# Thin items in fp32 column strips, and a thin tail ahead of a full block, in a mixture of 32 experts

**Profile.** How to read it: one execution, slowest core, us unless ns; L and a number is a source line. 1 busy time by engine, 2 the same in 40 slices (tenths; PEclk the granted TensorE clock), 3 DMA queues, 4 the chain that set the end, 5 groups by cost and what they waited for, 6 DMA issues and landing times.

```text
span 2203.0 us, 33791 instructions
## 1 busy us (share of the span) xinstructions
PE 2117.9 (96%) x10634; PEld 1764.7 (80%) x10635; DVE 1572.3 (71%) x1687; ACT 1336.2 (61%) x1532; POOL 365.3 (17%) x317
## 2 busy tenths in 40 slices
PE   7999999897899999999999999999999999999995
PEld 5889867897678888888888888888888888888884
DVE  4321189676677679799769999986776898677756
ACT  5111179444556567587657878775655777565745
POOL 1000000033411112122202121221111212111201
PEclk9999989998899999999999999999999999999998
DMA  5121300434798679799959999998777999767955
GB/s 204 58 77 58 115 1 1 172 116 130 174 370 307 215 237 374 258 360 380 350 197 362 373 378 372 379 364 269 241 233 234 338 378 366 244 226 247 329 179 191
DMA packets 267046, 543.01 MB, mean 246 GB/s; under 512 B 14725, under 2 KB 31391, under 8 KB 266896
## 3 DMA queue, kind: packets, MB, share of 16 engines
q1 hardware_dynamic: 248896, 490.48, 62.6%
q0 software_dynamic: 18096, 51.82, 9.7%
HBM read 501.78 MB, written 42.78 MB: 247 GB/s over the span
## 4 chain that ended last, share of the span: by engine, by line
PE 92%; DVE 3%; issue 2%; DMA 2%; ACT 1%; POOL 0%; SPq 0%; ACTq 0%; POOLq 0%; DVEq 0%
PE ps L765 87%; PE ps L1005 2%; PE ps L1012 2%; PE ps L897 1%; DMA weight_ring<-in_final_norm_g 1%; DMA weight_ring<-in_w_mix_in 0%; DVE m_max L1499 0%; DVE work L1538 0%; ACT weight_ring L1324 0%; PE ps L952 0%; DVE work L1551 0%; DVE hT_lo L1453 0%; DMA work<-normed_rows,idx_far 0%; DVE weight_ring L1804 0%; DMA expert_lists<-pay,dest_i 0%
## 5 line engine op out<-in xcount | busy, mean ns | idle before, releaser
L765 PE MATMUL ps<-hT_hi,hT_lo 128*128 128x512 f32 (+1 forms) x4256 | 1387.0, 390 | 3.5 <-DVE hT_lo L1749 2.5
L765 PEld LDWEIGHTS ps<-hT_hi,hT_lo 128*128 128x128 f32 x4256 | 798.0, 189 | 171.1 <-issue 9.4
L1253 ACT ACTIVATE hT_hi<-weight_ring 128x2048 fp32r<-128x2048 f32 x417 | 785.6, 1912 | 180.9 <-PE ps L765 122.0
L1728 DVE TENSOR_TENSOR slots_between<-weight_ring,hT_hi 128x2048 fp32r<-128x2048 f32 x245 | 552.0, 2284 | 111.7 <-ACT hT_hi L1253 111.4
L765 PE MATMUL ps<-slots_between,hT_lo 128*128 128x512 f32 x1344 | 524.9, 391 | 0.0
L1728 DVE TENSOR_TENSOR w_lo<-weight_ring,hT_hi 128x2048 fp32r<-128x2048 f32 x140 | 319.8, 2284 | 35.6 <-ACT hT_hi L1253 35.6
L765 PE MATMUL ps<-w_lo,hT_lo 128*128 128x512 f32 (+1 forms) x896 | 336.2, 375 | 0.0
L765 PEld LDWEIGHTS ps<-slots_between,hT_lo 128*128 128x128 f32 x1344 | 253.3, 188 | 54.2
L765 PEld LDWEIGHTS ps<-w_lo,hT_lo 128*128 128x128 f32 x896 | 169.4, 189 | 27.4
L651 POOL DMA_INDIRECT residual_rows<-work,idx_now x47 | 116.3, 2474 | 373.9 <-ACT work L1314 252.8
L645 POOL DMA_INDIRECT work<-normed_rows,idx_far x49 | 70.9, 1447 | 526.4 <-PE ps L1005 412.8
(11 more groups left out here) (275 smaller groups left out, 2475.8 us busy)
## 6 DMA issues: line engine op xcount, KB each, us to landing
weight_ring<-in_w_gate_up SPq DMA_DIRECT2D x280, 1024.0 KB, 10.4
weight_ring<-in_w_down SPq DMA_DIRECT2D x140, 1024.0 KB, 9.4
weight_ring<-in_w_mix_in SPq DMA_DIRECT2D x10, 1024.0 KB, 9.8
weight_ring<-in_x SPq DMA_DIRECT2D x8, 512.0 KB, 9.6
weight_ring<-in_w_mix_out SPq DMA_DIRECT2D x4, 1024.0 KB, 7.8
work<-in_x SPq DMA_DIRECT2D x8, 512.0 KB
residual_rows<-work SPq DMA_DIRECT2D x8, 512.0 KB
normed_rows<-work SPq DMA_DIRECT2D x8, 512.0 KB
```

Source lines behind the costliest of these rows:

```text
L765: return pe.matmul(o, l, r, start=first, stop=last)
L1253: act.activation(w_high_part(u), ring[:, home(u), :], ACT.Copy).then_inc(s["w_high_made"], 1)
L1728: dve.tensor_tensor(w_low_part(u), ring[:, home(u), :], w_high_part(u).bitcast(f32), ALU.subtract)\
```

**Starting point.**

| what | value |
|---|---|
| time, median of 3 runs | 2203.67 us (2203.4 to 2204.79) |
| span of the profiled execution | 2203.0 us |
| TensorE busy | 2117.9 us, 96% |
| VectorE busy | 1572.3 us, 71% |
| ScalarE busy | 1336.2 us, 61% |
| GpSimd busy | 365.3 us, 17% |
| HBM read, written | 501.78 MB, 42.78 MB |
| chain that ended last | PE 92%, DVE 3%, issue 2%, DMA 2% |
| 1 MB weight issues for experts | 280 of gate and up, 140 of down |

**Reference program.**

```python
logits = h @ router_w + router_b
top_logit, top_idx = lax.top_k(logits, 4)
gates = softmax(top_logit)
# for every expert e, on the rows of h that chose it:
gu = xb @ w_gate_up[e] + b_gate_up[e]          # 1024 -> 2048
gate, up = jnp.split(gu, 2, axis=-1)
gate = jnp.minimum(gate, 7.0); up = jnp.clip(up, -7.0, 7.0)
act = (up + 1.0) * (gate * sigmoid(1.702 * gate))
y = act @ w_down[e] + b_down[e]                # 1024 -> 1024
x[token] += y * gates[token, e]
out = rmsnorm(x) * final_norm_g
```

**Modification.** An item of at most 64 tokens ("half"), or at most 32 ("quarter"), becomes a thin item. It multiplies the unsplit fp32 weights in the ring by unsplit rows; the 512 columns of an output are cut into 2 strips of 256 or 4 of 128, which go to different partitions of one PSUM bank. ScalarE and VectorE then split no weights for it. An expert of 129 to 192 tokens (but for expert 0) becomes two items: first a thin one with its tail, then a full block of 128. For the second of the two the DMA queue loads no weights. The table grows from 64 to 128 places and gets a fifth row, and its VectorE chain gets some 13 links more. Gathers and scatters of thin items take 64 rows, not 128.

```diff
+FOLDS = {"half": 2, "quarter": 4}
+THIN = SHORT + 2
...
         def by_size(eng, size, body):
             with eng.If(size < P + 2):
-                body(("full",))
+                with eng.If(size < THIN):
+                    with eng.If(size < P // 4 + 2):
+                        body(("quarter",))
+                    with eng.Else():
+                        body(("half",))
+                with eng.Else():
+                    body(("full",))
...
+                            same = sp.value_load(table[4:5, bass.ds(k + 2, 1)], min_val=0, max_val=1)
+                            with sp.If(same > 0):
+                                for u in range(SLOTS):
+                                    sp.wait_ge(s["w_used"], k * 12 + (HI_SLOTS + u + 1))
+                                    sp.sem_inc(s_w[home(u)], 16)
+                            with sp.Else():
+                                for u in range(SLOTS):
+                                    sp.wait_ge(s["w_used"], k * 12 + (HI_SLOTS + u + 1))
+                                    sp.dma_start(unit_slot(u), unit_source(e, u)).then_inc(s_w[home(u)], 16)
...
+            def use_thin(it, u, folds):
+                side, c, half = UNITS[u]
+                few, cols = P // folds, HALF // folds
+                bank = ps[:, out_bank(side, c, 0, ("full",)), :]
+                raw = ring[:, home(u), :].rearrange("p (k n) -> p k n", k=4)
+                rows = a_thin if side == "d" else x_thin
+                pe.wait_ge(s_w[home(u)], arrived(u, it))
...
+                        for j in range(folds):
+                            mm(bank[few * j:few * j + few, 0:cols], picked[:, 0:few].bitcast(f32), mem_r[:, at + cols * j:at + cols * j + cols].bitcast(f32),
+                               True, False)
+                for kk in range(4):
+                    k = 4 * half + kk
+                    for j in range(folds):
+                        last = mm(bank[few * j:few * j + few, 0:cols], rows[:, k, 0:few], raw[:, kk, cols * j:cols * j + cols],
+                                  side == "d" and k == 0, k == KD - 1)
+                last.then_inc(s["w_used"], 1)
...
+            def thin_item(it, size_next, folds):
+                for u in range(6):
+                    use_thin(it, u, folds)
+                pe.wait_ge(s["a_made"], it * 2 + 2)
+                turn_thin(0, folds)
+                for u in range(6, 8):
+                    use_thin(it, u, folds)
+                pe.wait_ge(s["a_high"], it * 2 + 1)
+                turn_next(it, size_next, 0)
+                for u in range(8, 10):
+                    use_thin(it, u, folds)
+                turn_next(it, size_next, 1)
+                pe.wait_ge(s["a_made"], it * 2 + 3)
+                turn_thin(1, folds)
+                for u in range(10, SLOTS):
+                    use_thin(it, u, folds)
...
+            def high_next(it, size_next, us):
+                def pass_over():
+                    act.wait_ge(s["w_high_made"], it * 12 + (12 + us[0]))
+                    act.sem_inc(s["w_high_made"], len(us))
+                if_thin(act, size_next, pass_over, lambda: [high_unit(it + 1, u) for u in us])
...
+            link(dve.tensor_scalar(tmp, cnt, float(P), None, ALU.is_gt))
+            link(dve.scalar_tensor_tensor(out=tmp, in0=cnt, scalar=float(P + SHORT), in1=tmp, op0=ALU.is_le, op1=ALU.mult))
+            link(dve.scalar_tensor_tensor(out=tmp, in0=iota_e[:, :], scalar=0.0, in1=tmp, op0=ALU.is_gt, op1=ALU.mult))
+            link(dve.tensor_tensor(nch, nch, tmp, ALU.add))
```

More of the change, by code:

```diff
@@ L57 @@
 GROUP = 4
-MAX_ITEMS = EXPERTS + S * TOPK // CAP
+MAX_ITEMS = EXPERTS + S * TOPK // P
 HI_SLOTS = 4
@@ L225, in hymba_kernel @@
         split = hT_lo_r[:, :, :].rearrange("p k t -> p (k t)")
+        x_thin, a_thin = (r[:, :].rearrange("p (k b s t) -> p k b s t", k=KD, b=BLOCKS, s=2)[:, :, 0, 0, 0:SHORT] for r in (r_v, r_bias))
         x_split = split[:, 0:4096].rearrange("p (k b s t) -> p k b s t", k=KD, b=BLOCKS, s=2)
@@ L293, in hymba_kernel @@
         iota_pi = sb("iota_pi", [P, 1], i32)
[L294 to L297, removed]
+        t32 = wk[:, 4, 0:256].rearrange("p (a e) -> p a e", e=EXPERTS)
+        t1 = sb("t1", [P, 16])
+        table_f = sb("table_f", [P, 5])
+        table = sb("table", [5, P], i32)
         idx_next = sb("idx_next", [P, BLOCKS, 2])
@@ L414, in by_second, with if_thin @@
                 without()
+        def if_thin(eng, size, body, otherwise):
+            with eng.If(size < THIN):
+                body()
+            with eng.Else():
+                otherwise()
         def rows_of(kind):
-            return slice(0, P if kind == "full" else SHORT)
+            return slice(0, P if kind == "full" else P // FOLDS.get(kind, 2))
         def out_bank(side, c, b, kinds):
@@ L559, in _ @@
                             e = sp.value_load(table[0:1, bass.ds(k + 2, 1)], min_val=0, max_val=EXPERTS - 1)
-                            for u in range(SLOTS):
-                                sp.wait_ge(s["w_used"], k * 12 + (HI_SLOTS + u + 1))
-                                sp.dma_start(unit_slot(u), unit_source(e, u)).then_inc(s_w[home(u)], 16)
+                            same = sp.value_load(table[4:5, bass.ds(k + 2, 1)], min_val=0, max_val=1)
[7 more added lines that the diff above has]
+                                    sp.dma_start(unit_slot(u), unit_source(e, u)).then_inc(s_w[home(u)], 16)
             k = last
@@ L708, in _ @@
                                 pool.sem_inc(s["pool_waited"], 1)
-                                gather(0)
+                                if_thin(pool, size_far, lambda: gather(0, "short"), lambda: gather(0))
                                 pool.wait_ge(s_xturned[1], it + 2)
@@ L717, in _ @@
                             pool.sem_inc(s["pool_waited"], 1)
-                            scatter(0)
+                            if_thin(pool, size_now, lambda: scatter(0, "short"), lambda: scatter(0))
                             by_second(pool, size_now, lambda kind: scatter(1, kind),
@@ L998, in _ @@
                     pe.wait_ge(s["tab_f"], 1)
-                    pe.transpose(ps[0:4, 6, 0:64], table_f[:, :], ident[0:64, 0:64]).then_inc(s["tab_ps"], 1)
+                    pe.transpose(ps[0:5, 6, 0:P], table_f[:, :], ident[:, :]).then_inc(s["tab_ps"], 1)
             pe.wait_ge(s["tab_made"], 1)
@@ L1013, in turn_a, with turn_thin @@
                 last.then_inc(s["a_turned"], 1)
+            def turn_thin(c, folds):
+                for m in range(4 // folds):
+                    last = pe.transpose(ps[:, turn_bank(c, 0), P * m:P * m + P], up_b[:, 0, P * m:P * m + P], ident[:, :])
+                last.then_inc(s["a_turned"], 1)
+            def use_thin(it, u, folds):
[5 more added lines that the diff above has]
+                pe.wait_ge(s_w[home(u)], arrived(u, it))
+                if side == "d":
+                    pe.wait_ge(s["a_high"], it * 2 + (half + 1))
+                    if half == 0:
+                        pe.wait_ge(s["y_made"], it * 2 + 1)
+                else:
+                    if u == 0:
+                        pe.wait_ge(s["picked"], it + 1)
+                        pe.wait_ge(s_xhigh[0], it + 1)
+                    if half == 0:
+                        pe.wait_ge(s["silu_made"] if side == "g" else s["up_read"], it * 2 + 1)
+                        if c == 1:
+                            pe.wait_ge(s["y_made"], it * 2 + 1)
+                        at = (D if side == "u" else 0) + HALF * c
+                        for j in range(folds):
[7 more added lines that the diff above has]
+                last.then_inc(s["w_used"], 1)
@@ new lines, in turn_next @@
+            def turn_next(it, size_next, b):
+                if b == 0:
+                    with pe.If(size_next > 0):
+                        pe.wait_ge(s_gather[0], it * 16 + 32)
+                        turn_x(0)
+                else:
+                    with pe.If(size_next > P + 1):
+                        pe.wait_ge(s_gather[1], it * 16 + 32)
+                        pe.wait_ge(s_xlow[0], it + 2)
+                        turn_x(1)
+                    with pe.Else():
+                        pe.sem_inc(s_xturned[1], 1)
@@ L1053, in item @@
             def item(it, size_next, kinds):
+                if kinds[0] in FOLDS:
+                    thin_item(it, size_next, FOLDS[kinds[0]])
+                    return
                 for u in range(6):
@@ L1062, in item @@
                     use_unit(it, u, kinds)
[L1063 to L1066, removed]
+                pe.wait_ge(s["a_low"], it * 2 + 1)
+                turn_next(it, size_next, 0)
                 use_unit(it, 8, kinds)
@@ L1338, in rows_std_of, with x_next @@
                         .then_inc(s["rows_std"], 1)
+            def x_next(it):
+                act.wait_ge(s_xturned[0], it + 2)
```

(140 more changed lines are left out.)

**Predicted.** TensorE was taken as nearly always busy, with weights streaming just as fast. Split experts gain nothing; seven thin experts at 6 us save 42 us, less 3 us for the longer table: 2165 us, range 2100 to 2218.

**After the run.** Run time went up by 15.3%.

| | before | after |
|---|---|---|
| time, median of 4 runs | 2204.23 us (2203.4 to 2205.35) | 2542.32 us (2534.92 to 2543.79) |
| span of the profiled execution | 2203.0 us | 2541.9 us |
| TensorE busy | 2117.9 us | 2081.7 us |
| TensorE idle (span less busy) | 85.1 us | 460.2 us |
| mean granted clock of TensorE | 0.980 | 0.901 |

The ratio is 1.1527, with a 95% interval of 1.1511 to 1.1544. The change made the kernel 338 us slower. The products became cheaper, but TensorE stood idle 375 us longer.

The account below looks back on a forecast made before the run.

Parts of the forecast that it names:

- the sum: Whole kernel: seven experts of at most 64 tokens save 6 us each, 42 us, less 3 us for the longer table: 2165 us.
- Strips do overlap: Thin items' fp32 products: strips run at once, so 44 us in a row become 22 in two, 15 to 29 in four.
- A split expert gains nothing: Experts of 129 to 192 tokens: tail plus full block take 57 to 62 us, against 59 for a folded item.
- Seven at 6 us: Experts of at most 64 tokens: seven assumed, as the trace doesn't count them, each saving 6 us, so 42 us.
- the forecast gain of 39 us: Whole kernel: 42 us saved by thin experts, less 3 us for the longer table.
- The table's 3 us: Table of items: its greater length was to cost 3 us.
- The strongest way to slower: Thin items: strips run one after another, eight split experts cost 22 us more each, about 2440 us; slower in all 0.20.
- The milder one: GpSimd's scatter, list and gather must fit in a thin item; about 2225 us; chance of slower in all 0.20.

**Why the prediction was wrong.**

The main cause of the 338 us is the size of the program, not the work of the new items. With the new instructions in the loop, but with a table that never led to them, the kernel ran its old 35 items in 2564.88 us, against 2202.87 without them: the unused code alone cost 362 us. With the thin items run in a smaller program (one thin body with two strips for all of them, none with a folded block) the kernel took 2208.75 us.

- **The failed step is the sum.** The prediction priced every item by its own products, splits and weight stream, and took the table as the only cost to the items that didn't change. It had no term for a loop body that grew from three kinds of items to five, and so put at nothing what cost 362 us. The packets of instructions show the missing term: 54 in the whole kernel before, 560 after; between 700 and 2100 us, within the loop, none before and 367 after.
- **Which engines lose.** The unused code on ScalarE and VectorE alone made 2515.38 us, on TensorE alone 2326.03 us. In the first of these ScalarE waits at the head of almost every item, 369.6 us in 33 waits where the kernel before has 58.8 in 35, and TensorE, which lives on the split weights, waits behind both, 241.9 us in 35 waits.
- **The clock makes it worse.** With the unused code the same 10634 matmul records kept TensorE busy for 2198.4 us instead of 2117.9. Behind a wait of 12.39 us on ScalarE, in which TensorE had run out of split weights, the granted clock of the next 24 us was 0.72, that is, part of them at 1.2 and not at 2.4 GHz. With all of the unused code the profiled span is 360 us longer; the 280 us of it that aren't busy time are idle time of TensorE.
- **"Strips do overlap" was right.** Thirty-two fp32 products of 256 columns, one after another, took 0.44 us each; in two strips, in the smaller program, 896 took 203.2 us, 0.23 each, though a single record lasted 379 ns in both. In four strips a thin item cost 16.0 us, forecast 15 to 29; in two it cost 24.4, forecast 22. The prediction counted 100 products for it; with eight for the biases they are 104, which makes its 22 us 23. The Trainium skill's page "TensorEngine Tiling (Array Packing)", section "Theoretical Speedup", gives up to 2 times for a dimension of at most 64 and up to 4 times for 32; the 0.23 against 0.44 agree.
- **"A split expert gains nothing" was right.** Forecast were 57 to 62 us against 59; measured were 62.4 to 63.0 against 60.0, with two strips and without the fetches. So a split expert even loses 2.4 to 3.0 us, which over eight of them would be 19 to 24 us (an estimate) that the sum had at nothing.
- **Of the experts that are thin as a whole there were fewer, not smaller gains.** Seven at 6 us were taken; there are five, beside eight tails. In the smaller program a stretch with two of them and no split took 166.8 us instead of 179.9, one with a single one 63.0 instead of 72.0, so these three gained 6 to 9 us each. Over the loop the smaller program gained 13 us, splits and thin experts together, and lost them again at the start, where its first item took 8.5 us more without a folded block, and at the end. So the forecast gain of 39 us didn't come without the fetches either; what four strips and the folded block would add there was not run. The change itself took 2542.32 us, 23 us less than its own code unused: on balance its items save time there, and the code costs sixteen times as much.
- **The table's 3 us** were right for the wait alone: TensorE waited 3.7 us for it, before 0.6. The first expert product of the smaller program came 6.0 us later than before; the cause of the other 3 us was not followed.
- **The strongest way to slower** was named as strips that run in a row. That didn't happen; the time came out above that path's 2440 us by another mechanism. The milder one, GpSimd's chain of scatter, list and gather, didn't come either: ahead of turning the gathered rows TensorE stood idle 2.5 us in all before, and 0.0 after.

The Trainium skill's page "Runtime: NRT & Kernel Launch", section "Instruction fetch mechanics", states that a taken branch whose target lies outside the two pages of code that an engine holds makes it wait until a DMA has fetched the target's page. The traces agree in this: with the unused code on ScalarE and VectorE six packets arrive in a wait of 12.39 us on ScalarE, and the kernel before has none on that queue between 700 and 2100 us. Where between the programs the limit lies, no run here shows.

Left open: how much of a fetch's time is queueing behind the weight stream. In the changed kernel seven of ScalarE's waits, with six packets each on its queue and none on TensorE's, took 10.8 to 11.3 us at a DMA share of 0.96 to 1.03; two with four packets, and two on TensorE's queue, took 5.7 and 6.2 us at shares of 0.31 and 0.34. That is 1.8 to 1.9 us for a packet against 1.4 to 1.6. So a quiet DMA went with a shorter fetch, but not with a cheap one; two waits don't settle it, and some of the packets may be VectorE's.

**What to carry to other kernels.**

A loop whose body holds one copy of the code per kind of item can make the items of the old kinds pay for a new one, so look at the packets of the instruction queues inside the loop, before a branch is added and after. Between 700 and 2100 us the two programs of about 2205 us had none and five; the changed kernel had 367, and the one with unused code on TensorE alone, 123 us slower, had 52. Test a new kind first as unused code. Where it costs, take another kind out: here, one thin body in place of two, and no folded one, brought the fetches back to about those of the kernel before.

**What the runs showed of the hardware.**

- The two instruction queues belong to different engines: unused code on TensorE alone raised the first from 32 to 103 packets of 16 KB and left the other at 23; on ScalarE and VectorE it raised the second from 22 to 361 packets of 8 KB and left the first at 32.
- The fetched bytes are few, 5.9 MB of 545.6 in the whole kernel after, under 1% of the DMA engines' time. The price is the wait: with all of the new code unused, ScalarE had 33 waits of 10.9 us on the mean. In one such wait, with the unused code on ScalarE and VectorE alone, ScalarE was busy for 0.00 of 12 us.
- The kernel before and the smaller program, both with three bodies in the loop, have 54 and 61 instruction packets in all; those with five bodies on some engines or on all have 126 to 560. Whether the step between them is sharp was not tried.
